# Weighted sums of the last combine formed on TensorE with diagonal weight matrices

**Trace summary.** One profiled execution on the slowest core, in us unless ns is written; L12 is line 12 of the kernel. 1 busy time (PEld: TensorE's weight loads), 2 busy tenths in 40 slices (PEclk: granted clock), 3 DMA queues, 4 the chain that ended last, 5 costly groups with the idle time before them and its releaser, 6 DMA issues. The chain is left out here.

```text
span 3242.8 us, 29771 instructions
## 1 busy us (share of the span) xinstructions
PE 2922.5 (90%) x10698; PEld 1521.8 (47%) x10698; DVE 862.5 (27%) x1743; ACT 707.4 (22%) x1340; POOL 200.9 (6%) x253
## 2 busy tenths in 40 slices
PE   6989998999899886999999989898987879999993
PEld 4845554556545543444444444545444434444441
DVE  4433444655511124000000034426121230000004
ACT  2124444000002221111111123425122201111112
POOL 0030000000000001100000110000000020000002
PEclk9989999999999987999999989999999989999997
DMA  5181020111220124799999921011011259999996
GB/s 159 78 335 55 13 71 14 52 52 39 101 62 26 40 112 171 303 406 411 404 404 410 365 107 27 2 39 34 0 39 33 108 203 389 399 409 412 400 409 259
DMA packets 160166, 595.99 MB, mean 184 GB/s; under 512 B 41384, under 2 KB 95528, under 8 KB 133066
## 3 DMA queue, kind: packets, MB, share of 16 engines
q1 hardware_dynamic: 125978, 484.02, 39.4%
q0 software_dynamic: 22656, 75.55, 6.2%
q10 hardware_dynamic: 11440, 35.20, 2.8%
HBM read 523.36 MB, written 71.37 MB: 183 GB/s over the span
## 5 line engine op out<-in xcount | busy, mean ns | idle before, releaser
L2290 PE MATMUL psum<-sbuf 128*128 128x512 f32 x1024 | 453.3, 601 | 2.8 <-ACT sbuf L2406 2.2
L222 PE MATMUL psum<-sbuf 128*128 128x512 f32 x768 | 334.5, 598 | 11.3 <-PEq L153 11.3
L2290 PEld LDWEIGHTS psum<-sbuf 128*128 128x128 f32 x1024 | 194.3, 192 | 238.3 <-issue 233.4
L222 PEld LDWEIGHTS psum<-sbuf 128*128 128x128 f32 x768 | 146.8, 192 | 195.2 <-issue 195.2
L2332 PE MATMUL psum<-sbuf 128*128 128x512 f32 x512 | 227.8, 598 | 1.4 <-ACT sbuf L2420 1.4
L2302 PE MATMUL psum<-sbuf 128*64 128x512 f32 x512 | 226.6, 595 | 2.2 <-ACT sbuf L2406 2.2
L2304 PE MATMUL psum<-sbuf 128*64 128x512 f32 x512 | 226.6, 596 | 0.0
L2478 DVE TENSOR_TENSOR sbuf<-sbuf,psum 128x512 f32<-128x512 f32 x32 | 22.0, 688 | 619.4 <-PE psum L2290 617.8
L1479 PE MATMUL psum<-sbuf 128*128 128x512 f32 x384 | 167.8, 598 | 9.9 <-issue 9.9
L843 PE MATMUL psum<-sbuf 128*128 128x512 f32 x384 | 169.9, 603 | 6.9 <-DVE sbuf L1063 3.7
L1180 PE MATMUL psum<-sbuf 128*128 128x512 f32 x384 | 170.0, 602 | 6.0 <-PEq L153 6.0
(11 more groups left out here) (328 smaller groups left out, 3532.0 us busy)
## 6 DMA issues: line engine op xcount, KB each, us to landing
sbuf<-in_f_w_gate SPq DMA_DIRECT2D x64, 2048.0 KB, 13.8
sbuf<-in_f_w_up SPq DMA_DIRECT2D x64, 2048.0 KB, 18.7
sbuf<-in_f_w_down SPq DMA_DIRECT2D x64, 2048.0 KB, 18.3
y_slots<-sbuf POOLq DMA_DIRECT2D x48, 512.0 KB, 19.9
y_slots<-sbuf ACTq DMA_DIRECT2D x32, 512.0 KB, 11.6
sbuf<-in_e_w_in SPq DMA_DIRECT2D x24, 512.0 KB, 3.9
sbuf<-in_x SPq DMA_DIRECT2D x2, 4096.0 KB, 15.3
spectra<-sbuf ACTq DMA_DIRECT2D x8, 1024.0 KB, 3.9
```

Of the source, the lines that this page charges most:

```text
L222: t = nc.tensor.matmul(m.bank(2 * (blk % 4) + h), m.a(MT0 + c * S + blk * P, P), m.a(ww[c] + h * BANK, BANK), start=(c == 0), stop=(c == n ...
L2290: x = nc.tensor.matmul(m.bank(b), m.a(xt0 + c * P, P), m.a(wat[0][t] + c * EH, EH), start=(c == 0), stop=(c == KC - 1))
```

**Timings so far.**

- median of 3 runs (lowest to highest): 3244.04 us (3241.07 to 3246.45)
- profiled execution, its time and its span: 3244.41 us, 3242.8 us
- PE, DVE, ACT, POOL busy: 2922.5, 862.5, 707.4, 200.9 us
- first gather of the last combine is issued at: 3197.74 us
- last normalisation starts at: 3235.59 us
- gathers of the last combine, issue to landing (min / median / max): 2.3 / 7.0 / 11.5 us

**Computes.**

```python
g_gate = jnp.take_along_axis(g_prob, g_sel[:, None], axis=-1)
top_v, top_i = lax.top_k(e_logits, TOP_K)              # TOP_K = 2
weights = g_gate * jax.nn.softmax(top_v, axis=-1)
...
yb = lax.map(expert_block, (xb, blk_e)).reshape(cap, D)
y = jnp.zeros((N + 1, D), F32).at[buf_tok].add(yb.astype(F32) * buf_wt[:, None])[:N]
...
x = x + hier_moe(h, ...)
return rmsnorm(x, g_final)                             # x * rsqrt(mean(x*x) + EPS) * g
```

**Change tried.** In the last layer only, GpSimd builds 16 diagonal matrices of 128 x 128 (the identity times the column of weights) before it waits for the experts' outputs; they go into the region at `ME0`, which is not in use there. For each block TensorE waits for both gathered buffers and forms the weighted sum in PSUM with four matmuls of 128x128 by 128x512. VectorE adds the PSUM result to x once. A gathered buffer is free again when the matmuls of its block are done (`weighed`), and PSUM when VectorE has added it (`added`, now counted up by 2). Layer 0 keeps the old form.

```diff
--- before.py
+++ after.py
@@ -2493,14 +2493,25 @@
     rooted, inverted, normed = ph.sem("rooted"), ph.sem("inverted"), ph.sem("normed")
     turned, copied, stored, kv_ok = ph.sem("turned"), ph.sem("copied"), ph.sem("stored"), ph.sem("kv_ok")
     TURN_BANK, K_BANK, V_BANK = (0, 4), 2, 6
+    diag0, diag_ok, weighed = ME0, ph.sem("diag_ok"), ph.sem("weighed")
 
     @block.gpsimd
     def _(pool):
+        if out is not None:
+
+            for b in range(NB):
+                for k in range(2):
+                    x = nc.gpsimd.tensor_scalar(m.a(diag0 + (2 * b + k) * P, P), m.ident(), m.a(WT0 + 8 * k + b, 1),
+                                                None, ALU.mult)
+            x.then_inc(diag_ok, 1)
         pool.wait_ge(outputs_in, 2)
         for n in range(2 * NB):
             b, k = n // 2, n % 2
             if n >= NS:
-                pool.wait_ge(added, n - NS + 1)
+                if out is None:
+                    pool.wait_ge(added, n - NS + 1)
+                else:
+                    pool.wait_ge(weighed, (n - NS) // 2 + 1)
             pool.indirect_dma_start(
                 m.a(y0 + (n % NS) * D, D), None, y_dram,
                 bass.IndirectOffsetOnAxis(ap=m.a(SLOT0 + 8 * k + b, 1).bitcast(U32), axis=0))\
@@ -2525,7 +2536,15 @@
             nc.vector.scalar_tensor_tensor(out=m.a(to, D), in0=m.a(X0 + b * D, D), scalar=m.a(rs0 + b, 1),
                                            in1=m.a(GB0, D), op0=ALU.mult, op1=ALU.mult).then_inc(normed, 1)
 
-        for n in range(2 * NB):
+        if out is not None:
+            for b in range(NB):
+                dve.wait_ge(weighed, b + 1)
+                x = m.a(X0 + b * D, D)
+                nc.vector.tensor_tensor(x, m.bank(2 * (b % 4), D), x, ALU.add).then_inc(added, 2)
+                if b >= 1:
+                    mean_square(b - 1)
+                    normalise(b - 1)
+        for n in range(2 * NB if out is None else 0):
             b, k = n // 2, n % 2
             dve.wait_ge(y_in[n % NS], 16 * (n // NS + 1))
             if k:
@@ -2570,7 +2589,22 @@
             copy(NB - 2)
             copy(NB - 1)
 
-    if out is None:
+    if out is not None:
+        @block.tensor
+        def _(pe):
+            pe.wait_ge(diag_ok, 1)
+            for b in range(NB):
+                pe.wait_ge(y_in[2 * b % NS], 16 * (2 * b // NS + 1))
+                pe.wait_ge(y_in[(2 * b + 1) % NS], 16 * (2 * b // NS + 1))
+                if b >= 4:
+                    pe.wait_ge(added, 2 * b - 6)
+                for h in range(2):
+                    for k in range(2):
+                        x = nc.tensor.matmul(m.bank(2 * (b % 4) + h), m.a(diag0 + (2 * b + k) * P, P),
+                                             m.a(y0 + ((2 * b + k) % NS) * D + h * BANK, BANK),
+                                             start=(k == 0), stop=(k == 1))
+                x.then_inc(weighed, 1)
+    else:
         @block.tensor
         def _(pe):
             def memory_keys():
```

**Estimate beforehand.** It took VectorE's own work to bound the last combine from 3216.44 us: plus 1.8 + 1.23 + 4 x 3.1 + 9.1 ends at 3241.0, 1.8 us earlier. Weighing TensorE's clock, it predicted 3243.0 us, range 3239.0 to 3247.0.

**Outcome.** Change in run time: +0.16%.

| | before | after |
|---|---|---|
| median of 19 runs (lowest to highest) | 3244.78 us (3236.7 to 3250.66) | 3249.95 us (3242.12 to 3254.95) |
| ratio, with its 95% interval | | 1.0016 (1.0009 to 1.0022) |
| span of the profiled execution | 3242.8 us | 3245.8 us |
| first gather of the last combine is issued at | 3197.74 us | 3197.45 us |
| from there to the end of the span | 45.06 us | 48.35 us |

The kernel became slower, by 5.2 us by the medians; the interval of the ratio stands for 2.9 to 7.1 us. The profiled executions put 48.35 - 45.06 = 3.3 us of it in the last combine.

A forecast was written before the change was run, and what follows sets the result against it.

The forecast's parts named there:

- the price of a block on TensorE: Last combine: four added matmuls a block at 0.44 us, 1.8 us at full clock, 3.5 us at the granted 0.50.
- the verdict: Whole kernel: faster by over 0.2% 0.05, within 0.2% 0.91, slower by over 0.2% 0.04.
- VectorE's pace: Last combine: falls from 3.98 to about 3.1 us a block, estimated as 1.23, 0.6 for small steps, 1.28.
- the tail: After the last accumulation: 1.93 us of square, root and reciprocal, 1.28 us of normalising, 5.9 us of store.
- VectorE's saving: Each block of the last combine: two VectorE passes of 1.28 us become one add from PSUM of 1.23 us.
- The clock: TensorE in the last combine: granted at 0.50; return to full held only a little likelier than not, given gaps.
- The gathers cannot move: Last combine: DMA is full to 3228, the last gather lands near there, and the end follows at 3240.1 to 3241.9.
- The diagonals: Built while GpSimd idles, off the path; no time charged.
- The way to the other side: Last combine: TensorE stays at 1.2 GHz, five blocks of 3.54 us from 3216.44, about 3245.7 us; no separate chance given.
- the prediction's own sum: Last combine from 3216.44, TensorE at full clock: 1.8 + 1.23 + 4 x 3.1 + 9.1 ends at 3241.0, 1.8 us earlier.

**Why the prediction was wrong.**

**The main cause.** The change made TensorE the limit of the last combine, at nearly twice the price that the prediction had put on it. A call of a float32 matmul of 128x128 by 128x512 is two MATMUL instructions of 0.43 us here, so the four calls of a block are eight instructions and take 3.43 us at full clock, and the first block, started at half clock, took 6.13 us. TensorE worked 30.4 of the 48.35 us from the first gather's issue to the end, almost without a gap. With half of TensorE's matmuls left out and everything else the same, that stretch fell to 43.69 us, below the 45.06 us of the kernel before. With the clock kept up and a buffer for every gather the stretch took 45.49 us: there TensorE's pace only took the gain away. The rest of the loss came with the start at half clock (1.95 us) and the ring of eight buffers (0.91 us).

The Trainium skill, page "FP8 and Floating Point Precision", section "TensorE Precision Notes", says that true FP32 goes through the array in four passes. The trace agrees: 64 instructions of the last combine at 0.43 us for 32 calls make 0.86 us a call, and an estimate from that page, four passes of 512 columns at 2.4 GHz, is 4 x 0.213 = 0.85 us.

**Where the prediction failed: the price of a block on TensorE.** It divided the 453.3 us of the expert matmuls by their 1,024 entries, got 0.44 us, and charged that for each of four calls: 1.8 us a block at full clock, 3.5 at half. The 0.44 us was right for an entry (0.43 in this stretch); but the profile counts instructions, and a call is two. One trip of the expert loop in the source has 16 such calls and shows as 32 entries, so the page of before held the answer. Measured were 3.43 us a block at full clock, nearly twice the 1.8. That is the term that was mis-sized, and with it the verdict falls: VectorE's pace, put at 3.1 us a block, never came into play. The kernel with half of the matmuls left out is nearly the one that the prediction priced: 1.96 us a block on TensorE, VectorE's adds 2.94 to 2.95 us apart, and a stretch 1.37 us shorter than before, where the prediction had 1.8 us. Three smaller terms were off as well, the start at half clock, the landing of the gathers and the tail, told below. Another 0.7 us of the distance lies in the base: the forecast stood on a median of 3244.04 us of 3 runs, and 19 runs have 3244.78.

**VectorE's saving.** That the two passes of 1.28 us a block would be one add of 1.23 us was right, measured 1.22 to 1.23 us. VectorE's accumulations had started 3.98 us apart per block; the adds came 3.43 us apart. But that gain of 0.55 us a block only counts from a later start. Before, VectorE used the first row 4.3 us behind the first gather's issue (3197.74), and worked while the gathers landed:

```profile
3202.01 1.28 DVE L2534 SCALAR_TENSOR_TENSOR sbuf<-sbuf 128x1024 f32<-128x1024 f32 x1 [19.74 <-DMA sbuf<-y_slots,sbuf]
```

Now its first add came 12.8 us behind it, since TensorE waits for both rows and then needs a whole block's time. With 16 gather buffers and the clock kept up the last weighted row was in x 35.85 us behind the first gather's issue, and before the change 35.92: the lead and the lag cancel.

**The clock.** The forecast held it a little likelier than not that it would come back. It did, within TensorE's first block (0.50 at 3204, 0.89 as the mean of 3208 to 3212 us, 1.00 from there on), with TensorE busy without a pause. The reason given for the doubt, that TensorE works with gaps, did not hold: at 3.43 us a block there were none but 0.22 us before the last. The start at half clock still cost 1.95 us: with 16 buffers the stretch took 47.44 us without and 45.49 us with matmuls that kept the clock up (the first block 5.83 against 3.78 us). With 8 buffers the same edit brought only 0.66 us (48.35 to 47.69), as TensorE then waited 0.79 and 0.91 us for the last two pairs. The Trainium skill, page "TensorE: Matmul & The Clock Gate", section "What's actually happening", has the throttled state as the default, which activity releases, and not a boost; the windows agree, at 0.50 before the first matmul and 1.00 once it had worked.

**"The gathers cannot move."** They moved. The prediction took the landing of the last gather over from the kernel before. But a buffer was now free only when TensorE had done a whole block, and GpSimd's last gather was issued 24.5 us behind the first instead of 21.2. In the changed kernel this cost 0.52 us, the difference to 16 buffers in the last two blocks. With VectorE's old additions put back and TensorE's sums formed for nobody, the stretch was still 1.55 us longer (46.61 against 45.06 us): GpSimd sat idle for 3.59 us until TensorE's first block of 6.16 us had freed a buffer.

**The diagonals.** That they would be built while GpSimd idles was right: 16 of them took 9.30 us, and GpSimd then waited another 46.2 us for the experts. They didn't slow what ran beside them either: from one trip of the expert loop to the next (L2290 on TensorE) there were 34.82 us before (3119.59 to 3154.41) and 34.81 us in the trip in which the diagonals were built (3119.31 to 3154.12).

**The tail.** The prediction carried over the 1.93 us between the last sum and the last normalisation. It became 2.34 us. In both kernels VectorE normalises block 6 behind the last sum of block 7, and only then takes up block 7's mean. But before, block 6's mean and root came between the two accumulations of block 7, and its normalisation started 0.11 us behind the last sum (3233.66):

```profile
3232.19 0.15 DVE L2513 TENSOR_SCALAR sbuf<-sbuf 128x1 f32<-128x1 f32 x1
...
3233.77 1.28 DVE L2525 SCALAR_TENSOR_TENSOR sbuf<-sbuf 128x1024 f32<-128x1024 f32 x1
```

With one add a block there is no such place: block 6's mean and root come behind the last add (3236.07) as well, and its normalisation starts 0.52 us behind it, at 3236.59. That is 0.41 us of the loss, and it stays in every kernel of this form.

**The way to the other side.** The prediction named TensorE as what could make the kernel slower, but by a clock that never comes back: five blocks of 3.54 us from 3216.44 on, and 3245.7 us. The kernel took 3249.95 us with the clock up from its second block on. That the 3.54 us of this rival lie near the measured 3.43 is chance: it puts half the price on a block and then half the clock. With 3.43 us a block in the prediction's own sum, 3216.44 + 5 x 3.43 + 1.23 + 9.1 us end at 3243.9, 1.1 us later than before, so the price alone turned the forecast round. The other 2.2 us are what the sum did not have: TensorE came to the fourth block not at 3216.44 but about 0.9 us later as measured from the first gather (the first block took 6.13 us), and then come 0.52 us of waits for late gathers, 0.41 us of the tail, and 0.3 us in small pieces (0.18 of it in the last store).

**The sum.** The 3.29 us of the last combine: 0.43 with TensorE at full clock and gathers free (0.41 of it the tail), 1.95 for the start at half clock, and 0.91 with eight buffers again (0.52 for late gathers, 0.30 for a later return of the clock in that execution, 0.09 in small pieces: TensorE's start 0.05 later, the rest at the end). These shares hold in this order; taken with eight buffers, the clock is worth 0.66 us and the buffers then 2.20. The ratio's interval, 2.9 to 7.1 us, holds that sum. What lies between it and the 5.2 us of the medians, 1.9 us, was not found in any stage by these runs and stays open. Nothing points at a cost of the diagonals ahead of the combine: over the changed kernel and its six variants, all of which build them, the timed difference from before (by the ratios) less that of the stretch is 0.2 us in the mean, from -1.6 to 3.0 us. Each stretch above is one profiled execution, and the timed ratios of the experiments all have 1 in their intervals; so it is the traces that tell the causes apart. The medians bear out this much: the intervals with 16 buffers and the clock kept up, and with half the work and the clock kept up (both 0.9989 to 1.0007), lie below that of the changed kernel (1.0009 to 1.0022).

**What to carry to other kernels.**

Before pricing a matmul from the profile, hold the count of its group against the calls of the source in one trip of its loop: in this float32 kernel each call was two entries. Work moved from one engine to another in a pipeline is worth the new pace only if the new stage also starts early; a stage that waits for two inputs and then works 3.4 us gave back at the start what it saved later. When a slow consumer holds the buffers, its first slow block delays the loads as well: with one of clock and buffers mended 0.66 or 0.91 us came back, with both 2.86.

**What the runs showed of the hardware.**

TensorE's clock fell again in the middle of the combine when its work was halved. With blocks of 1.96 us and idle times of 0.55 to 1.10 us it stood at 1.00; it fell in an idle time of 2.90 us (the granted clock was 0.76 in 3224 to 3228), and the block that followed took 3.52 us. With the clock kept up ahead and the work halved, 2.68 us of idle time stood before a block of 3.65 us, while idle times of up to 1.59 us before it had left the clock at 1.00. In the first of these kernels the end hung on the last gather all the same; in the second the slow block held VectorE up, by a wait of 2.63 us.
